# Block 2's attention with heads in pairs, and the branch steps in the first nine turns of the head loop

### What does this kernel compute?

```python
def block_attention(q, k, v):                # per 128 queries
    logits = jnp.einsum('bqhd,bkhd->bhqk', qblk, k).astype(jnp.float32) * SM_SCALE
    p = jax.nn.softmax(logits, axis=-1).astype(v.dtype)
    return jnp.einsum('bhqk,bkhd->bqhd', p, v)

def conformer_branch(z, dw_w, dw_b, ln_g, ln_b):
    a, g = jnp.split(z, 2, axis=-1)
    u = depthwise_conv(a * jax.nn.sigmoid(g), dw_w) + dw_b      # 31 taps
    return jax.nn.silu(layernorm(u, ln_g, ln_b))

def shortconv_branch(z, w):
    b_gate, c_gate, h = jnp.split(z, 3, axis=-1)
    return b_gate * depthwise_conv(c_gate * h, w)               # 3 taps

def mix_stream(z, k, v, rope, ...):
    q = mla_queries(z[..., :Q_END], g_q, w_q_b, rope)
    attn = block_attention(q, k, v)
    conf = conformer_branch(z[..., ROPE_END:CONF_END], ...)
    sc = shortconv_branch(z[..., CONF_END:], sc_dw_w)
    merged = jnp.concatenate([rmsnorm(attn, g_branch[:512]), rmsnorm(conf, g_branch[512:768]),
                              rmsnorm(sc, g_branch[768:])], axis=-1)
    return merged @ w_o
```

### Which lines change?

- The output matmuls of two heads are issued together and alternate, key tile by key tile, between PSUM partitions 0 to 63 and 64 to 127 (`out_pair`, after every second head). The transposed probabilities get four buffers instead of two.
- The branch steps stand in turns 0 to 8 of both layers: behind scores (and the pair's output) on PE, between copy and exponential on ACT, between two heads' normalisations and maxima on DVE.
- Queries are rotated in two parts: PE issues the first part after the sixth of the eight query products, and DVE works on it before the last taps. All taps are done before the first maximum; for that layer 0 does five instead of four taps behind each input unit.
- Behind the heads, two output blocks (the short convolution's, 6 and 7, now first) are begun before the sum of squares of the attention output.
- `LATE_FIRST` is also used in block 1's output units, where the order of four blocks changes with it.

```diff
...
     HYB_TILES = 12
-    LATE_FIRST = [4, 5, 6, 7, 0, 1, 2, 3]
+    LATE_FIRST = [6, 7, 4, 5, 0, 1, 2, 3]
...
-    c_pT = r("c_pT", [P, 2, 2 * TB])
+    c_pT_low = r("c_pT_low", [P, 2, 2 * TB])
     c_stat = r("c_stat", [P, TB])
     c_rstd = r("c_rstd", [P, TB])
+    c_pT_high = Region(Y0, Y0 + 4 * TB * 4)("c_pT_high", [P, 2, 2 * TB])
+
+    def c_pT(i):
+        return (c_pT_low if i % 4 < 2 else c_pT_high)[:, i % 2, :]
+
...
-    STEPS = ["conf_mean", "center", "sums", "rstd", "silu", "again", "last"]
+    PE_STEPS = {0: ["mean"], 2: ["sums"], 3: ["sc"], 6: ["again"]}
+    ACT_STEPS = {2: ["squares"], 3: ["rstd"], 4: ["sc_rstd"], 5: ["silu"], 7: ["last"]}
+    DVE_STEPS = {1: ["center"], 4: ["scaled"], 5: ["sc"], 8: ["last"]}
...
-            self.hooks = dict(zip(range(8, 15) if l == 0 else range(2, 9), STEPS))
-            self.taps = 4 if l == 0 else 8
...
+        def rotations(g):
+            for h in range(4):
+                pe.wait_ge(flag("job_read"), L.jobs * (l + 1) - HEADS + 4 * g + h + 1)
+                last = nc.tensor.matmul(psum[0:QK, 4 + 2 * g + h // 2, (h % 2) * SEQ:(h % 2 + 1) * SEQ], sc("rot2")[0:QK, 0:QK],
+                                        c_Q[0:QK, 4 * g + h, 0:SEQ], start=True, stop=True)
+            last.then_inc(flag("q_rot"), 1)
...
                     nc.tensor.matmul(o, w_hi, c_ql[:, k, 0:T], start=False, stop=False)
                     last = nc.tensor.matmul(o, w_lo, c_qh[:, k, 0:T], start=False, stop=(k == 1))
                 last.then_inc(unit_done if h == 3 else flag("job_done"), 1)
+                if half == 1 and h == 1:
+                    rotations(0)
 
         pe.wait_ge(flag("K_ready"), l + 1)
-        for g in range(2):
-            for h in range(4):
-                pe.wait_ge(flag("job_read"), L.jobs * (l + 1) - HEADS + 4 * g + h + 1)
-                last = nc.tensor.matmul(psum[0:QK, 4 + 2 * g + h // 2, (h % 2) * SEQ:(h % 2 + 1) * SEQ], sc("rot2")[0:QK, 0:QK],
-                                        c_Q[0:QK, 4 * g + h, 0:SEQ], start=True, stop=True)
-            last.then_inc(flag("q_rot"), 1)
+        rotations(1)
         pe.wait_ge(flag("q_rotated"), 2 * l + 1)
-        pe.wait_ge(flag("K_ready"), l + 1)
...
-        def out_of(i):
+        def out_pair(i):
             st, h = L.heads[i]
             first, n = keys(st)
             if i == 0:
                 pe.wait_ge(flag("q_rotated"), 2 * l + 2)
-            if i % 2 == 0 and i:
-                pe.wait_ge(flag("o_heads_read"), L.at // 2 + i // 2)
-            pe.wait_ge(flag("pT_ready"), L.at + i + 1)
-            r0 = (h % 2) * DV
-            o = psum[r0:r0 + DV, 6, 0:SEQ]
+            else:
+                pe.wait_ge(flag("o_heads_read"), (L.at + i) // 2)
+            pe.wait_ge(flag("pT_ready"), L.at + i + 2)
             for k in range(n):
-                last = nc.tensor.matmul(o, c_v[:, first + k, h * DV:(h + 1) * DV], c_pT[:, i % 2, k * SEQ:(k + 1) * SEQ],
-                                        start=(k == 0), stop=(k == n - 1))
-            last.then_inc(flag("o_head"), 1)
+                for m in range(2):
+                    last = nc.tensor.matmul(psum[m * DV:(m + 1) * DV, 6, 0:SEQ], c_v[:, first + k, (h + m) * DV:(h + m + 1) * DV],
+                                            c_pT(i + m)[:, k * SEQ:(k + 1) * SEQ], start=(k == 0), stop=(k == n - 1))
+            last.then_inc(flag("o_pair"), 1)
 
...
-            if step == "conf_mean":
+            if step == "mean":
                 pe.wait_ge(flag("branches_done"), l + 1)
+                pe.wait_ge(flag("q_rotated"), 2 * l + 2)
                 for i in range(2):
...
-                n = 3 * l + (1 if step == "sums" else 3)
                 if step == "again":
                     pe.wait_ge(flag("sc_rstd"), l + 1)
-                pe.wait_ge(flag("branch_sq"), n)
+                pe.wait_ge(flag("conf_sq"), 2 * l + (1 if step == "sums" else 2))
...
-            if step == "rstd":
-                pe.wait_ge(flag("branch_sq"), 3 * l + 2)
+            if step == "sc":
+                pe.wait_ge(flag("sc_sq"), l + 1)
                 pe.wait_ge(flag("branch_rstd"), 2 * l + 1)
                 for i in range(2):
...
         scores(0)
         scores(1)
         for i in range(len(L.heads)):
-            if i in L.hooks:
-                branch_pe(L.hooks[i])
             turned(i)
             if i + 2 < len(L.heads):
                 scores(i + 2)
-            if i:
-                out_of(i - 1)
-        out_of(len(L.heads) - 1)
-        if len(L.heads) in L.hooks:
-            branch_pe(L.hooks[len(L.heads)])
-        pe.wait_ge(flag("branch_rstd"), 2 * l + 2)
-        for i in range(4):
-            pe.wait_ge(flag("attn_sq"), 4 * l + i + 1)
-            last = nc.tensor.matmul(bank(7, T), ones[:, :], c_att_sq[:, i, 0:T], start=(i == 0), stop=(i == 3))
-        last.then_inc(flag("attn_sum"), 1)
+            if i and i % 2 == 0:
+                out_pair(i - 2)
+            for step in PE_STEPS.get(i, []):
+                branch_pe(step)
+        out_pair(len(L.heads) - 2)
+
+        def attn_sums():
+            pe.wait_ge(flag("branch_rstd"), 2 * l + 2)
+            for i in range(4):
+                pe.wait_ge(flag("attn_sq"), 4 * l + i + 1)
+                last = nc.tensor.matmul(bank(7, T), ones[:, :], c_att_sq[:, i, 0:T], start=(i == 0), stop=(i == 3))
+            last.then_inc(flag("attn_sum"), 1)
+
+        def block_of(k):
+            if k == LATE_FIRST[2]:
+                attn_sums()
+            pe.wait_ge(x_ready, KT * (L.split + 2) + LATE_FIRST.index(k) + 1)
 
         out = L.base + L2_IN + 3
-        first_units(pe, out, x_hi, x_lo, T, lambda k: pe.wait_ge(x_ready, KT * (L.split + 2) + LATE_FIRST.index(k) + 1), order=LATE_FIRST)
+        first_units(pe, out, x_hi, x_lo, T, block_of, order=LATE_FIRST)
         for u in range(out + FIRST, out + KT):
             unit(pe, u, x_hi, x_lo, T)
...
         exp(0)
         exp(1)
         for i in range(len(L.heads)):
-            if i in L.hooks:
-                branch_act(L.hooks[i])
             n = 4 if L.heads[i][0] == 0 else 2
             act.wait_ge(flag("pT_ps"), L.at + i + 1)
-            if i >= 2:
-                act.wait_ge(flag("o_head"), L.at + i - 1)
-            nc.scalar.activation(c_pT[:, i % 2, 0:n * SEQ], cells(4, 8, P)[:, 0:2 * n, :].rearrange("p a b -> p (a b)"),
+            if i >= 4:
+                act.wait_ge(flag("o_pair"), (L.at + i - 4) // 2 + 1)
+            nc.scalar.activation(c_pT(i)[:, 0:n * SEQ], cells(4, 8, P)[:, 0:2 * n, :].rearrange("p a b -> p (a b)"),
                                  ACT.Copy).then_inc(flag("pT_ready"), 1)
+            for step in ACT_STEPS.get(i, []):
+                branch_act(step)
             if i + 2 < len(L.heads):
                 exp(i + 2)
-        if len(L.heads) in L.hooks:
-            branch_act(L.hooks[len(L.heads)])
-        for i in range(4):
+        def branch_hi(k):
+            nc.scalar.activation(x_hi[:, k, 0:T], merged(k, T), ACT.Copy).then_inc(split_hi, 1)
+
+        def attn_sq(i):
             act.wait_ge(flag("o_heads_read"), (L.at + len(L.heads)) // 2 - 3 + i)
             nc.scalar.activation(c_att_sq[:, i, 0:T], c_o[:, i, 0:T], ACT.Square).then_inc(flag("attn_sq"), 1)
-        act.wait_ge(flag("branch_normed"), 4 * (l + 1))
-        for k in LATE_FIRST[0:2]:
-            nc.scalar.activation(x_hi[:, k, 0:T], merged(k, T), ACT.Copy).then_inc(split_hi, 1)
+
+        for i in range(3):
+            attn_sq(i)
+        act.wait_ge(flag("o_pair"), (L.at + len(L.heads)) // 2)
+        act.wait_ge(flag("branch_normed"), 4 * l + 2)
+        branch_hi(LATE_FIRST[0])
+        attn_sq(3)
+        branch_hi(LATE_FIRST[1])
+        act.wait_ge(flag("branch_normed"), 4 * l + 4)
+        branch_hi(LATE_FIRST[2])
+        branch_hi(LATE_FIRST[3])
         act.wait_ge(flag("attn_sum"), l + 1)
         exp_set()
         link(nc.scalar.activation(stat[:, 0:T], bank(7, T), ACT.Ln, bias=eps[:, 1:2], scale=1.0 / (4 * P)))
         exp_set()
         nc.scalar.activation(rstd[:, 0:T], stat[:, 0:T], ACT.Exp, scale=-0.5).then_inc(flag("attn_rstd"), 1)
-        for k in LATE_FIRST[2:4]:
-            nc.scalar.activation(x_hi[:, k, 0:T], merged(k, T), ACT.Copy).then_inc(split_hi, 1)
...
             elif j < L2_IN - 1:
-                do_taps(4)
+                do_taps(4 if l else 5)
...
-        for i in range(3):
-            next_lo(dve, L.base + L2_IN + i)
-            do_taps(6)
...
-            if step == "conf_mean":
+            if step == "taps":
                 do_taps(len(taps))
                 dve.wait_ge(flag("taps"), len(tap_done))
                 dve.sem_inc(flag("branches_done"), 1)
...
-            if step == "silu":
+            if step == "scaled":
                 dve.wait_ge(flag("branch_rstd"), 2 * l + 1)
                 for i in range(2):
```

(32 more changed lines are left out.)

### What did one profiled run look like?

The page is one execution under the profiler, slowest core; times in us unless marked ns, Lnnn a source line. Parts: engine busy times, 40 slices in busy tenths (PEclk is TensorE's granted clock), DMA queues, the critical chain, the costliest instruction groups (busy, mean ns, idle before and its releaser), DMA issues.

```text
span 1872.0 us, 27006 instructions
## 1 busy us (share of the span) xinstructions
PE 1687.3 (90%) x10974; PEld 1450.7 (77%) x10974; DVE 1232.1 (66%) x1668; ACT 488.0 (26%) x1009; POOL 473.1 (25%) x368
## 2 busy tenths in 40 slices
PE   7888589999787899999988979999999788989997
PEld 6776479999687799998744748888888475679996
DVE  7752458887776788868874474444444696568886
ACT  3323222111350412222345351111011424541111
POOL 2300124443231444412200302121221130134442
PEclk9999799999898999999988989999999898999998
DMA  7445665555464655554200203233333141035551
GB/s 264 147 151 176 226 213 165 178 177 166 169 214 158 213 178 177 176 177 158 90 1 1 84 19 112 90 101 92 98 97 94 35 136 43 23 102 180 178 177 49
DMA packets 69876, 247.28 MB, mean 132 GB/s; under 512 B 7456, under 2 KB 10528, under 8 KB 69664
## 3 DMA queue, kind: packets, MB, share of 16 engines
q1 hardware_dynamic: 69792, 246.18, 40.2%
HBM read 245.10 MB, written 1.05 MB: 131 GB/s over the span
## 4 chain that ended last, share of the span: by engine, by line
PE 60%; DVE 29%; ACT 5%; issue 5%; POOL 1%; DMA 1%; SPq 0%; DVEq 0%; POOLq 0%; ACTq 0%
PE psum L319 13%; PE psum L321 12%; PE psum L320 12%; DVE lo_ring L294 9%; DVE relu L1125 4%; DVE hid_lo L1126 3%; PE psum L335 3%; PE psum L337 2%; PE psum L336 2%; PE psum L1449 2%; PE psum L953 2%; DVE c_conf L1678 2%; DVE x L1088 1%; PE psum L1473 1%; PE psum L409 1%
## 5 line engine op out<-in xcount | busy, mean ns | idle before, releaser
L1905 POOL TENSOR_SCALAR hi_ring<-raw_ring 128x1024 fp32r<-128x1024 f32 x364 | 472.9, 1302 | 1372.0 <-PE psum L321 675.4
L294 DVE TENSOR_TENSOR lo_ring<-raw_ring,hi_ring 128x1024 fp32r<-128x1024 f32 x364 | 542.4, 1492 | 92.8 <-POOL hi_ring L1905 59.8
L319 PE MATMUL psum<-x_hi,hi_ring 128*128 128x256 f32 (+1 forms) x1424 | 447.5, 314 | 22.6 <-DVE lo_ring L294 22.5
L320 PE MATMUL psum<-x_lo,hi_ring 128*128 128x256 f32 (+1 forms) x1424 | 442.1, 310 | 0.0
L321 PE MATMUL psum<-x_hi,lo_ring 128*128 128x256 f32 (+1 forms) x1424 | 441.7, 310 | 0.0
L319 PE MATMUL psum<-hid_hi,hi_ring 128*128 128x256 f32 (+1 forms) x1024 | 316.8, 309 | 4.2 <-DVE hid_lo L1126 4.2
L321 PE MATMUL psum<-hid_hi,lo_ring 128*128 128x256 f32 (+1 forms) x1024 | 315.0, 308 | 0.0
L320 PE MATMUL psum<-hid_lo,hi_ring 128*128 128x256 f32 (+1 forms) x1024 | 313.7, 306 | 0.0
L319 PEld LDWEIGHTS psum<-x_hi,hi_ring 128*128 128x128 f32 x1424 | 275.7, 194 | 41.9 <-DVE lo_ring L294 27.8
L320 PEld LDWEIGHTS psum<-x_lo,hi_ring 128*128 128x128 f32 x1424 | 275.7, 194 | 13.5 <-issue 0.2
L321 PEld LDWEIGHTS psum<-x_hi,lo_ring 128*128 128x128 f32 x1424 | 275.4, 193 | 13.2
(11 more groups left out here) (370 smaller groups left out, 1932.0 us busy)
## 6 DMA issues: line engine op xcount, KB each, us to landing
raw_ring<-weights SPq DMA_DIRECT2D x460, 512.0 KB, 4.0
h_const<-hyb_consts SPq DMA_DIRECT2D x1, 1088.0 KB, 11.6
x<-xT SPq DMA_DIRECT2D x1, 1024.0 KB, 5.8
x<-ctxT SPq DMA_DIRECT2D x1, 1024.0 KB, 17.1
outT<-x SPq DMA_DIRECT2D x1, 1024.0 KB, 4.8
shared<-shared_consts SPq DMA_DIRECT2D x1, 398.0 KB, 13.7
par<-params SPq DMA_DIRECT2D x1, 301.5 KB, 6.4
```

What stands on the lines that cost most here:

```text
L294: nc.vector.tensor_tensor(lo_ring[:, u % SPLIT_SLOTS, :], raw_ring[:, UNIT_AT[u] % RAW_SLOTS, :], hi_ring[:, u % SPLIT_SLOTS, :].bitcast(F ...
L319: nc.tensor.matmul(bank(u % BANKS, T), w_hi, hi[:, k, 0:T], start=(k == 0), stop=False)
L320: nc.tensor.matmul(bank(u % BANKS, T), w_hi, lo[:, k, 0:T], start=False, stop=False)
L1905: nc.gpsimd.tensor_scalar(hi_ring[:, u % SPLIT_SLOTS, :], raw_ring[:, slot, :], 1.0, 0.0, ALU.mult, ALU.add).then_inc(hi_ready, 1)
```

### How long did it take before?

| | |
|---|---|
| time before, median of 3 runs | 1869.27 us (1866.08 to 1869.99) |
| time of the profiled execution | 1873.77 us |
| its span in the profile | 1872.0 us |
| mean granted TensorE clock | 0.953 |
| PE busy | 1687.3 us, 90% of the span |
| DVE busy | 1232.1 us, 66% |
| ACT busy | 488.0 us, 26% |
| PE share of the chain that ended last | 60% |
| DVE share of that chain | 29% |

### Did it help?

The edit hardly moved the run time (-0.42%).

The changed kernel takes 1859.88 us (median of 6 runs, 1859.60 to 1868.54) against 1869.63 us before (6 runs, 1866.08 to 1873.61). The ratio is 0.9958, 95% interval 0.9942 to 0.9974: 5 to 11 us faster, where 30 us were forecast. The profiled execution took 1859.7 us, close to the median; the one before took 1873.77 us, 4 us above its median, so the two traces differ by more than the kernels do.

The account below looks back on a forecast made before the run. Layer 0's attention was taken as bound by PE waiting for DVE, then by busy PE, then by branch round trips between PE, ACT and DVE. Layer 0's -17 and layer 1's -13 sum to -30 us: 1840 us, between 1829 and 1855.

Parts of the forecast that it names:

- the waits in the latent turns: Layer 0's second part, 26.0 us: three more branch sums of nearly 1.9 us against 5.6 us given back; with waiting, +1.
- the context turns: Layer 0's third part: eight context heads without round trips at 2.4 us each, plus 7 us behind them: -19 us.
- the forecast's tail of 7 us: Layer 0's third part, behind the eight context heads: 7 us of the 26 forecast instead of 45 us.
- the steps' place: Layer 0's third part, 45.1 us: branch steps' round trips between PE, ACT and DVE hold up context heads; without them, -19 us.
- the taps: Layer 0's input units: eleven taps moved there, 0.73 us each on a busy DVE, start keys and values 8 us later.
- the start of the heads: Layer 0's first part, 22.4 us: half the rotation hides behind query products, no tap stands between heads; about -7 us.
- layer 1: Layer 1's attention: earlier rotation, eight heads' outputs (-7.5) and fewer round trips in its last 28.8 us, together -13 us.

### Why was the prediction right in direction and wrong in size?

The prediction was 1840 us, between 1829 and 1855 us. It took 30 us off: 17 in layer 0 and 13 in layer 1. Measured were 1859.88 us, ratio 0.9958 (0.9942 to 0.9974), some 8 us less. By the traces, of which the one before is 4 us above its median, layer 0's touched stages took 5.6 us less and layer 1's 7.1 us.

**The main cause.** The gain is that of a new place for each branch step within its turn. The kernel before with that alone, behind the turn's matmuls on PE, between copy and exponential on ACT, and between normalising and maximum on DVE, had the ratio 0.9960 (0.9945 to 0.9975), the same as the whole change. Its stretch from layer 0's turn 8 to the first output unit fell from 44.4 to 36.2 us: PE waited 3.1 us less, and its matmuls, at a granted clock of 0.95 instead of 0.85, took 5.1 us less. Layer 1 fell by 3.7 us. The changed kernel with the steps put back ahead of their turns was not run, so that the place carries the gain there too is argued from the equal size.

Everything else in the change then nets to about nothing: the earlier rotation gave 5.0 us and the pairs relieved PE, but three things ate that up. Eleven early taps put the keys back by 8.2 us. Branch steps in the latent turns brought waits with them. And a ring of DVE and ACT takes over where PE has less to do: a head is normalised, the next head's maxima are taken, its exponentials are computed, and only then can it be normalised. Leaving the normalising multiplications out of the changed kernel moved its ratio from 0.9958 to 0.9900, 10.8 us, with the same matmuls on PE. Left out of the kernel before, they gave 7 us, in the first heads, the context turns and layer 1, but nothing in turns 2 to 7: the pairing brought these turns to the ring as well.

**Wrong: the waits in the latent turns, put at +1 us.** The prediction saw that alternating matmuls overlap, and this held: 16 instructions in 1.95 us against 8 in 1.87 us. It gave each of six latent heads of layer 0 0.93 us, set three branch sums of 1.9 us against that, and added 1 us for waiting. PE's work came out as reckoned, 25.94 us of matmuls against 26.00, but PE waited 5.8 us: the six turns went from 26.0 to 31.7 us. Two things had been left out. The first is the ring: with layer 0's steps moved to the context turns, PE had 20.5 us of matmuls in the same six turns and they took 22.4 us, as the ring closes in 3.93 us, against 4.6 us of matmuls per latent head before. So the pairs gave 3.6 us in six turns, 0.6 us a head, not 0.93. The second is the steps themselves, with some 4 us more of waits: 2.34 us on PE ahead of one branch sum, and 3.86 us on DVE for exponentials that stood on ACT behind the SiLU step and its table loads. Issuing the pair one head after the other made PE work 2.7 us longer in those turns, and they took 0.9 us longer.

**Wrong: the context turns.** The prediction set 2.4 us for each, 19.2 us for eight, without adding up what DVE and ACT do one after the other. The ring takes 2.71 us: 0.17 and 0.62 us of normalising, 0.68 and 0.17 us of maxima, then two exponentials, with their hand-overs. With the last branch step among them the eight turns took 22.5 us (991.8 to 1014.3). That the stretch to the first output unit took 25.3 us where 26 were forecast is luck: it ends earlier only because the sum of squares of the attention output, which the forecast's tail of 7 us held, moved behind the first output blocks, and 4.6 us came back there. From turn 8 to layer 1's keys the gain was 14.5 us instead of 19.

**Half right: the steps' place.** The round trips between PE, ACT and DVE were rightly named as what holds up the context heads, but their disappearance was put down to the move to earlier turns. With layer 0's steps put back in turns 8 to 16 and kept in their new place within a turn, turns 2 to 7 took 9.3 us less, the stretch behind them 9.0 us more, and the touched stages differed by 0.3 us, in a trace of the fastest of ten runs; by the ratios that kernel was 2.8 us slower, with intervals that overlap. Which turn holds a step matters by no more than a few us; what stands behind it on the same engine is worth the whole gain.

**Right: the taps.** Eleven taps at 0.73 us, on a DVE with nothing idle, were to delay the keys by 8 us. It was 8.2 us, and PE waited for DVE's last split:

```profile
920.03 0.66 PE L1406 MATMUL psum<-c_kh,hi_ring 128*64 128x512 f32 x1 [8.32 <-DVE c_kl L1762]
```

Before it was 2.29 us:

```profile
913.11 0.66 PE L1401 MATMUL psum<-c_kh,hi_ring 128*64 128x512 f32 x1 [2.29 <-DVE c_kl L1743]
```

With the taps put behind the weight splits of the key and query products the keys started 8.3 us earlier, but only some 4 us of it lasted: from the keys to turn 2 it took 3.0 us longer, and the rest was lost behind turn 8, where nothing had been changed.

**Too large: the start of the heads and layer 1.** The earlier rotation was to give 7 us and gave 5.0: before, DVE's rotation already ran beside the second half of PE's. Layer 1 was to give 13 us, 7.5 of them from its pairs, and gave 7.1. The new place of the steps alone gave 3.7 us there, which leaves 3.4 us for pairs, rotation and tail together. It has the same ring and the same steps in latent turns, but no run took these 3.4 us apart.

**Still open.** No run held the granted clock fixed, so whether it rose because the waits went is not shown; it was 0.85 from turn 8 on before, 0.93 after, and 0.95 with the place within the turn alone. The traces are one for each kernel, and the stages behind layer 1's attention, which no edit touches, differ by up to 2.4 us between them, so a difference of a us or two in a stage means little. Ahead of block 2 they differ more: the first input unit of layer 0 starts between 842.5 and 848.7 us in the traces of the changed kernel and its variants, whose code is the same up to there, and at 846.2 us before. What the new order of four blocks in block 1 is worth can't be seen against that.

### What carries over to other kernels?

In a software pipeline over several engines, add up for each turn not only the work of the busiest engine but each ring that passes from engine to engine and back, with the order of issue in it; a saving on the busiest engine is worth only the distance to the next ring (here 0.6 of 0.93 us). A side step that depends on another engine belongs behind the turn's own work, not ahead of it: that alone was worth as much as the whole change. Work moved into an earlier stage delays what follows by its full length if the engine there has no idle time (here 8.2 us for eleven taps), however small it looks per unit. And a stretch that ends at a mark can look as forecast because work has moved behind the mark: follow it to a point that both kernels reach with the same work done.

### What did the runs show of the hardware?

Matmuls whose outputs take 64 partitions each overlap even when they don't alternate: sixteen instructions, eight for each half of the output partitions, took 2.86 us one head after the other, 1.95 us alternating, and a head's eight alone 1.87 us. In the trace of the former the second head's first matmul starts 0.92 us after the first head's, which still has three to start.
